# Reading 22 weight blocks as half the rows of 1024 columns instead of all rows of 512, with each product spread over two ring slots

## The chip, the cores and the metric

One core of a Trainium2 chip (trn2). The metric is the device time in microseconds of one run of the whole kernel. TensorE multiplies matrices, VectorE and ScalarE do elementwise work, GpSimd issues the indirect reads (gathers), SyncE (SP) issues the weight reads.

## What is computed

Two transformer blocks on 256 tokens of width 1024, in f32. The first block has two layers; a layer is a token mixer (mLSTM in layer 0, latent attention, MLA, in layer 1), a product-key expert layer ("PEER"), and a gated embedding. Cut to what matters:

```python
for i in range(2):
    x = layer_norm(ALPHA * x + mix(x), ln_g[i, 0], ln_b[i, 0])     # MLA ends in  o @ w_out
    x = layer_norm(ALPHA * x + peer_ffn(x, peer_w_q[i], ...), ln_g[i, 1], ln_b[i, 1])
    x = x + sigmoid(x @ ple_w_gate[i]) * (p[i] @ ple_w_proj[i])

def peer_ffn(x, w_q, sub_keys, u, v):      # per token: 8 heads, top 16 of 128 x 128 experts
    q = (x @ w_q).reshape(T, 8, 2, 128)
    s = einsum('thcd,hcnd->thcn', q, sub_keys)
    ... top 16 of each half, top 16 of their sums -> expert_idx, gates
    act = gelu(einsum('thkd,td->thk', u[expert_idx], x))
    return einsum('thk,thkd->td', gates * act, v[expert_idx])
```

So each token reads 128 rows of 4 KB from `u` and 128 from `v`, per layer. The second block (attention, convolution, a gated recurrence, a feed-forward of 2816, again a gated embedding) comes after and has no experts.

## The kernel before, in words

**Passes.** The expert rows are gathered by 128 tokens at a time: one indirect read fetches row c of each of 128 tokens, 512 KB. There are 8 passes of 128 such gathers, in the order layer, token tile, table: pass 0 is layer 0, tile 0, `u`; pass 1 the same with `v`; and so on to pass 7. The rows land in a ring of 12 slots (`ROWS`, `SLOTS`), and gather n waits until the row 12 before it has been used. In a `u` pass VectorE uses every row (`use_row`, L914). In a `v` pass VectorE adds up four rows of every eight (L918), rows 0 to 3, 8 to 11, 16 to 19, and TensorE the other four (`pe_share`, L936 on, with a diagonal matrix of gates that ScalarE builds in `act_share`, L954, into four buffers). A pass never stops: everything else of the kernel's middle runs beside it, and VectorE's code puts `gather_some(k)`, "use k rows now", between its own steps. GpSimd does nothing but issue gathers (L869).

**What runs beside which pass.** Layer 1 for tile 0 (embedding of layer 0, MLA, routing) runs beside passes 2 and 3, that for tile 1 beside 4 and 5, layer 1's embedding of tile 0 beside 6. Routing (`peer_route`) finds the expert numbers: keys are transposed, the tile's queries `x @ w_q` (2048 columns) are made in four blocks of 512 columns (`e` = 0 to 3: 4 x 8 matmuls of 128 columns by 128 tokens), ScalarE copies each out (`QP`), and scores of group g (4 matmuls) follow from queries of block g. VectorE then picks (`picks`): per group it does two rows, waits for the group's scores, and takes the best 16 of four lists with some rows between; afterwards `best_pairs` for either half of the heads writes `IDX` (L1142), the numbers by which the next pass gathers. In layer 1, `pe_share` blocks of six TensorE rows lie between the query blocks: share 0 to 6, block 0, share 6 to 12, block 1, scores 0, share 12 to 18, block 2, scores 1, share 18 to 24, block 3, scores 2, share 24 to 30, scores 3, and the rest of the pass. VectorE enters with four rows done in the phase before (`weigh`), then does 10 and 2 before it first waits for scores.

**Weights.** `stream` lists all weight blocks in order of use; SP walks it (`store_and_load`, L526 to L550). There are three ring slots of 2 MB (`ring`), five after the gathers. SP issues block n when block n-3's last reader has signalled, which `weight_read` notes down; the order of loads is thus fixed. A block is as a rule 512 columns by all 8 row blocks of 128: on each partition 8 runs of 2 KB. TensorE waits for a block (`landed`), then makes the products that need it. `embed` (gate products `g0`, `g1`, 512 columns each), `mla` (output products `m0`, `m1`) and `peer_route` are the users that the change touches.

**PSUM banks.** Six banks for results; `job` hands them out in turn, `bank_ready` and `bank_free` are their semaphores. During a routing two are held for TensorE's row sums (`accA`, `accB`), four rotate.

Of the kernel before, what the change touches and what calls it, by code (L numbers as in the profile page):

```python
# [97 lines left out]
def build(nc, a, consts, cwhere, scratch, out):  # L98
    ctx = ExitStack()
    with ctx:  # L100
# [98 lines left out]
        def enter_cols(key, w, edges):  # L199
            for i in range(len(edges) - 1):  # L200
                enter(f"{key}{i}", cols(w, edges[i], edges[i + 1]))

        w_in = a["a_w_in"][0]
        for key, c0, c1 in (("a_gate", 2048, 2064), ("a_q", 0, 512), ("a_k", 512, 1024), ("a_v0", 1024, 1536),
# [4 lines left out]
        def enter_route(l, tag):  # L209
            enter(f"keys{tag}", a["peer_sub_keys"][l].rearrange("h c n d -> n (h c) d"))  # L210
            enter_cols(f"peer_q{tag}_", a["peer_w_q"][l], [0, 512, 1024, 1536, 2048])

        def enter_ple(l, tag):
            enter(f"ple_proj{tag}", cols(a["ple_w_proj"][l], 0, D))
            enter_cols(f"ple_gate{tag}_", a["ple_w_gate"][l], [0, 512, 1024])

        def enter_mla(tt):
            enter(f"kv_down{tt}", cols(a["kv_w_down"], 0, KVR + ROPE))
            enter(f"dq{tt}", cols(a["b_w_dq"][0], 0, QR))
            enter(f"kv_up{tt}", cols(a["kv_w_up"], 0, 2048))  # L220
            enter_cols(f"uq{tt}", a["b_w_uq"][0], [0, 768, 1536])
            enter_cols(f"b_out{tt}", a["b_w_out"][0], [0, 512, 1024])

# [20 lines left out]
        enter("ple2_proj", cols(a["ple_w_proj_2"][0], 0, D))  # L244
        enter_cols("ple2_gate", a["ple_w_gate_2"][0], [0, 512, 1024])

# [16 lines left out]
        def weight_read(key, name):  # L263

            released[place[key]] = jobs[name]

# [39 lines left out]
        def pe_rows(pe, w, name, lhs, tt, c0, n):  # L306

            b = job(name)
            if turn(name) > 1:
                pe.wait_ge(bank_free(name), turn(name) - 1)  # L310
            k = w.shape[1]
            for i in range(k):
                last = mul(b[:, 0:n], lhs[:, i, tt * P:(tt + 1) * P], w[:, i, c0:c0 + n], i == 0, i == k - 1)
            last.then_inc(bank_ready(name), 1)
            return last

        def pe_colpair(pe, w, name, rhs, starts, m=P, t=slice(0, T)):
# [203 lines left out]
        def store_and_load(block):  # L521

            @block.sync
            def _(sp):
# [4 lines left out]
                for n, ap in enumerate(stream):  # L529
# [11 lines left out]
                    if before:  # L541
                        i, use = released[before[-1]]
                        sp.wait_ge(sems[f"bank_ready{i}"], use)
# [506 lines left out]
        def peer_route(block, st, l, tiles, tag):  # L1050
# [124 lines left out]
            if l == 0:  # L1175
                later["scores"] = lambda: [scores(1, g) for g in range(4)]
                later["picks"] = lambda: picks(1)

            @block.tensor
            def _(pe):  # L1180
# [14 lines left out]
                if l == 1:  # L1195
                    pe_share_begin(beside)
                for e in range(5):
                    if l == 1:
                        pe_share(beside, 6 * e, 6 * e + 6)
# [12 lines left out]
                if l == 1:  # L1212
                    pe_share(beside, 30)

            @block.scalar
            def _(act):
# [7 lines left out]
                for e in range(4):  # L1224
                    if l == 1:
                        act_share(beside, 6 * e, 6 * e + 6)
                    for i in range(len(tiles)):
# [21 lines left out]
        def embed(block, st, src, gate_key, proj_key, which, before=None, tiles=BOTH):  # L1249
# [8 lines left out]
            def _(pe):  # L1258
# [19 lines left out]
                for name in [f"xt{tt}{g}" for tt in tiles for g in range(2)]:  # L1278
                    pe.wait_ge(bank_free(name), turn(name))
                for cb in range(2):  # L1280
                    pe.wait_ge(*landed(f"{gate_key}{cb}"))
                    w = slot_of(f"{gate_key}{cb}")
                    for tt in tiles:
                        pe_rows(PE, w, f"g{cb}{tt}", XT, tt, 0, 512)
                    weight_read(f"{gate_key}{cb}", f"g{cb}{tiles[-1]}")

# [41 lines left out]
        def mla(block, st, tt, KNT, VM, KRT):  # L1328
# [27 lines left out]
            def _(pe):  # L1356
# [90 lines left out]
                for g in range(2):  # L1447
                    pe.wait_ge(bank_free(f"yt{tt}{g}"), turn(f"yt{tt}{g}"))
                for cb in range(2):
                    pe.wait_ge(*landed(f"b_out{tt}{cb}"))  # L1450
                    w = slot_of(f"b_out{tt}{cb}")
                    pe_rows(PE, w, f"m{cb}{tt}", XT, tt, 0, 512)
                    weight_read(f"b_out{tt}{cb}", f"m{cb}{tt}")
                pe_vector("g10", "b_lng")
# [960 lines left out]
```

## Time and profile before

| | |
|---|---|
| median of 3 runs | 2457.5 us (2451.4 to 2459.43) |
| the profiled execution | 2447.25 us, span 2445.4 us |
| TensorE busy | 1631.4 us, 67% |
| VectorE busy | 1361.8 us, 56% |
| ScalarE busy | 312.1 us, 13% |
| GpSimd busy | 988.2 us, 40% |
| moved by DMA | 694.37 MB, 284 GB/s over the span |
| gathers' queue (q0) | 148576 packets, 540.09 MB, 57.9% of 16 engines' span |
| SP's queue (q1) | 80706 packets, 153.22 MB, 17.5% |

The gathers run from about 298 to 1870 us. A table by stage (columns: stretch, length, busy us and instructions of each engine, granted TensorE clock, DMA share, GB/s) shows which engine is full in which stage; the orders of time of single engines show what each waited for. In these, the columns are start, duration, engine, line and operation, out<-in, count, and in brackets the idle time before it with what ended it. A matmul in f32 has two records.

### The profile page before, as it was taken

The numbers are of one execution on the slowest core, as the hardware profiler recorded it, in microseconds if no ns is written. First come the engines' busy times: TensorE is split into PE (matmuls) and PEld (weight loads), VectorE is DVE, ScalarE is ACT, GpSimd is POOL, SyncE is SP. The second block draws the span as 40 slices with busy tenths as digits, with TensorE's granted clock in tenths as the row PEclk, the third lists the DMA queues.
The fourth block names the chain that finished last, engine by engine and source line by source line (L and its number), as shares of the span: only waits on it lengthen the run. The fifth ranks groups of instructions, "written<-read, shape, count | busy, mean of one in ns | idle before, by whom it ended". The sixth has DMA issues, their size and how long they took to land. (4 is left out here: it accounts for less than half of the span.)

```text
span 2445.4 us, 16839 instructions
## 1 busy us (share of the span) xinstructions
PE 1631.4 (67%) x5324; PEld 993.5 (41%) x5324; DVE 1361.8 (56%) x2980; ACT 312.1 (13%) x756; POOL 988.2 (40%) x1049
## 2 busy tenths in 40 slices
PE   8989400067747549775755886301777998999997
PEld 6556300033315326322533532100323677778743
DVE  0132698868588864778786487898444154210002
ACT  1111000011112111111211011100111222110002
POOL 0000176666665555665555566666663000000000
PEclk9869755588977669986867997655988985699998
DMA  7304299999999999999999999999996761023421
GB/s 246 115 1 155 98 384 367 376 340 357 375 397 404 399 383 372 377 367 394 398 404 366 362 362 378 384 409 391 364 363 235 213 220 35 34 104 121 174 84 52
DMA packets 229369, 694.37 MB, mean 284 GB/s; under 512 B 21102, under 2 KB 35133, under 8 KB 228642
## 3 DMA queue, kind: packets, MB, share of 16 engines
q0 software_dynamic: 148576, 540.09, 57.9%
q1 hardware_dynamic: 80706, 153.22, 17.5%
q8 instruction: 43, 0.70, 0.1%
q14 instruction: 44, 0.36, 0.0%
HBM read 690.61 MB, written 2.62 MB: 283 GB/s over the span
## 5 line engine op out<-in xcount | busy, mean ns | idle before, releaser
L271 PE MATMUL bank<-ROWS,DG 128*128 128x512 f32 (+1 forms) x1032 | 513.2, 655 | 286.8 <-issue 185.6
L869 POOL DMA_INDIRECT ROWS<-in_peer_u,IDX x512 | 484.2, 946 | 435.7 <-DVE ROWS L914 175.9
L914 DVE SCALAR_TENSOR_TENSOR ROWS<-ROWS,XP 128x1024 f32<-128x1024 f32 x512 | 599.9, 1215 | 33.7 <-issue 31.6
L869 POOL DMA_INDIRECT ROWS<-in_peer_v,IDX x512 | 487.3, 952 | 303.5 <-issue 130.6
L271 PEld LDWEIGHTS bank<-ROWS,DG 128*128 128x128 f32 x1032 | 211.2, 211 | 582.1 <-issue 454.5
L918 DVE SCALAR_TENSOR_TENSOR XP<-ROWS,GATE,XP 128x1024 f32<-128x1024 f32 x252 | 323.4, 1283 | 189.0 <-DMA ROWS<-in_peer_v,IDX 163.8
L271 PE MATMUL bank<-XT,ring 128*128 128x256 f32 (+2 forms) x1488 | 284.9, 350 | 19.5 <-issue 16.9
L271 PEld LDWEIGHTS bank<-XT,ring 128*128 128x128 f32 (+1 forms) x1488 | 248.8, 194 | 55.8 <-issue 28.4
L271 PE MATMUL bank<-ring,XT 128*128 128x512 f32 (+6 forms) x608 | 236.2, 550 | 28.8 <-issue 25.9
L354 POOL TENSOR_TENSOR stat<-stat,CN 128x2 f32<-128x2 f32 x5 | 3.5, 705 | 494.1 <-DVE stat L443 446.6
L271 PEld LDWEIGHTS bank<-ring,XT 128*128 128x128 f32 x608 | 116.5, 205 | 143.9 <-issue 134.7
L271 PE MATMUL bank<-KEYT,QP 128*128 128x128 f32 x128 | 21.3, 327 | 225.1 <-issue 225.0
L954 ACT ACTIVATE DG<-CN,GATE 128x128 f32<-128x128 f32 x256 | 94.7, 398 | 481.0 <-PE bank L271 245.6
L271 PEld LDWEIGHTS bank<-KEYT,QP 128*128 128x128 f32 x128 | 20.6, 243 | 226.5 <-issue 226.4
L2306 DVE TENSOR_TENSOR FT<-bank,SGF 128x256 f32<-128x256 f32 x22 | 9.3, 425 | 146.3 <-ACT SGF L2295 146.3
L1079 DVE MAX8 TV<-bank 128x8 f32<-128x128 f32 x64 | 14.2, 284 | 120.2 <-PE bank L271 119.4
L271 PE MATMUL bank<-XT,ROWS 128*128 128x256 f32 x352 | 77.4, 379 | 0.0
L271 PEld LDWEIGHTS bank<-XT,ROWS 128*128 128x128 f32 x352 | 66.8, 190 | 9.0
L1188 PE MATMUL bank<-CN,ring 128*128 128x128 f32 x48 | 10.9, 423 | 85.8 <-issue 81.9
L354 POOL TENSOR_TENSOR VR<-VR,CN 128x2 f32<-128x2 f32 x8 | 5.6, 698 | 150.6 <-DVE VR L807 150.6
L271 PE MATMUL bank<-VEC,CN 13*128 13x512 f32 x84 | 49.3, 731 | 16.0 <-DVEq L459 8.8
L271 PE MATMUL bank<-ring,FT 128*128 128x512 f32 x120 | 51.8, 592 | 0.0
(354 smaller groups left out, 1518.6 us busy)
## 6 DMA issues: line engine op xcount, KB each, us to landing
ring<-in_peer_w_q SPq DMA_DIRECT2D x12, 2048.0 KB
ring<-in_ple_w_gate SPq DMA_DIRECT2D x9, 2048.0 KB
ring<-in_a_w_in SPq DMA_DIRECT2D x6, 2048.0 KB
ROWS<-in_peer_u,IDX POOLq DMA_INDIRECT x512
ROWS<-in_peer_v,IDX POOLq DMA_INDIRECT x512
ring<-in_b_w_out SPq DMA_DIRECT2D x4, 2048.0 KB
ring<-in_ffn_w_gate SPq DMA_DIRECT2D x3, 2048.0 KB
ring<-in_ffn_w_up SPq DMA_DIRECT2D x3, 2048.0 KB
```

The source lines that it names most:

```text
L271: return mm(out_, lhsT, rhs, start=start, stop=stop, skip_group_check=True)
L354: G.tensor_tensor(cells, cells, CN[:, at:at + cells.shape[1]], ALU.pow).then_inc(*tick(name_out))
L869: G.indirect_dma_start(ROWBUF[slot(n, c)][:, :], None, tables[table], bass.IndirectOffsetOnAxis(IDX[:, tt, c:c + 1], axis=0)).then_inc(row ...
L914: V.scalar_tensor_tensor(row, row, 1.0, XP[:, :], ALU.mult, ALU.mult, accum_out=ACTV[:, tt, c:c + 1]).then_inc(row_used, 1)
L918: V.scalar_tensor_tensor(XP[:, :], row, gate, XP[:, :], ALU.mult, ALU.add).then_inc(row_used, 1)
L954: A.activation(DG[tensor_used(n, x) % DIAGS][:, :], ident, ACT.Copy, scale=GATE[:, tt, c:c + 1]).then_inc(diag_ready, 1)
L1079: V.max(vals[:, k, at:at + 8], source(k)).then_inc(*tick("dve_step"))
L1188: last = tr(b[:, j * P:(j + 1) * P], w[:, 4 * g + j, :], ident)
L2306: V.tensor_tensor(FT[:, f, :], b[:, T:2 * T], SG[f % 2][:, :], ALU.mult).then_inc(bank_free(f"gu{f}"), 1)
```

## The change

A helper `enter_deep` puts 1024 columns by four row blocks into a slot: on each partition 4 runs of 4 KB, the same 2 MB. Two such blocks (row blocks 0 to 3, then 4 to 7) take the place of two blocks of 512 columns, for the embedding gates (all five embeddings), the attention output and layer 1's queries. A product of 512 columns now adds up over both slots: `pe_rows_deep` takes all its banks at the start, does the first half of every product, signals `half_read` to SP, then does the second half. In the routing of layer 1 (`route_with_share`) queries 0 and 1 are made together over two slots, then 2 and 3; scores of groups 0 and 1 come after the third query block and scores 2 and 3 after share 24 to 30; ScalarE builds twelve diagonals between copies, not six. Layer 0's routing stays as it is.

```diff
+        def enter_deep(key, w, c0):
+            for half in range(2):
+                enter(f"{key}{half}", cols(w, c0, c0 + 1024)[:, half * KD // 2:(half + 1) * KD // 2, :])
...
-            enter_cols(f"peer_q{tag}_", a["peer_w_q"][l], [0, 512, 1024, 1536, 2048])
+            if l == 0:
+                enter_cols(f"peer_q{tag}_", a["peer_w_q"][l], [0, 512, 1024, 1536, 2048])
+            else:
+                for x in range(2):
+                    enter_deep(f"peer_q{tag}_{x}", a["peer_w_q"][l], x * 1024)
...
-            enter_cols(f"ple_gate{tag}_", a["ple_w_gate"][l], [0, 512, 1024])
+            enter_deep(f"ple_gate{tag}_", a["ple_w_gate"][l], 0)
...
-            enter_cols(f"b_out{tt}", a["b_w_out"][0], [0, 512, 1024])
+            enter_deep(f"b_out{tt}", a["b_w_out"][0], 0)
...
-        enter_cols("ple2_gate", a["ple_w_gate_2"][0], [0, 512, 1024])
+        enter_deep("ple2_gate", a["ple_w_gate_2"][0], 0)
...
+        def pe_rows_deep(pe, key, tag, lhs, tiles):
+
+            names = [f"{tag}{cb}{tt}" for tt in tiles for cb in range(2)]
+            for name in names:
+                job(name)
+                if turn(name) > 1:
+                    pe.wait_ge(bank_free(name), turn(name) - 1)
+            for half in range(2):
+                pe.wait_ge(*landed(f"{key}{half}"))
+                w = slot_of(f"{key}{half}")
+                for tt in tiles:
+                    for cb in range(2):
+                        name = f"{tag}{cb}{tt}"
+                        for k in range(KD // 2):
+                            x = half * KD // 2 + k
+                            last = mul(result(name)[:, :], lhs[:, x, tt * P:(tt + 1) * P], w[:, k, cb * 512:cb * 512 + 512], x == 0, x == KD - 1)
+                        if half == 1:
+                            last.then_inc(bank_ready(name), 1)
+                if half == 0:
+                    last.then_inc(*tick("half_read"))
+                    released[place[f"{key}0"]] = now("half_read")
+            weight_read(f"{key}1", names[-1])
...
+            def route_with_share():
...
+                pe_share_begin(beside)
+                for e in range(4):
+                    pe_share(beside, 6 * e, 6 * e + 6)
+                    x, half = divmod(e, 2)
+                    names = [f"q{2 * x}0", f"q{2 * x + 1}0"]
...
+                    PE.wait_ge(*landed(key))
+                    w = slot_of(key)
+                    for i, name in enumerate(names):
+                        for j in range(4):
+                            for k in range(KD // 2):
+                                y = half * KD // 2 + k
+                                last = mul(result(name)[:, j * P:(j + 1) * P], w[:, k, (4 * i + j) * P:(4 * i + j + 1) * P], XT[:, y, t],
+                                           (y, j) == (0, 0), y == KD - 1)
...
+                    if e == 2:
+                        score_groups((0, 1))
+                pe_share(beside, 24, 30)
+                score_groups((2, 3))
+                pe_share(beside, 30)
...
-                    if l == 1:
-                        act_share(beside, 6 * e, 6 * e + 6)
+                    if l == 1 and e % 2 == 0:
+                        act_share(beside, 6 * e, 6 * e + 12)
```

## Rows read from the trace of the kernel before

**Rows 1.** Busy time by stretch: stretch, length, PE, PEld, DVE, ACT, POOL, clock, DMA.

```profile
900.00:1000.00 100.00, 90.54 (x408) 59.02 (x407) 46.97 (x126) 12.65 (x34) 51.80 (x56) 0.95 0.97 361
1000.00:1080.00 80.00, 58.63 (x118) 23.52 (x116) 63.52 (x157) 11.28 (x30) 54.61 (x56) 0.91 0.98 371
1320.00:1420.00 100.00, 90.72 (x397) 58.79 (x396) 45.11 (x121) 12.25 (x33) 49.84 (x54) 0.92 0.95 350
1600.00:1680.00 80.00, 0.00 (x0) 0.00 (x0) 71.78 (x120) 0.26 (x1) 54.10 (x59) 0.50 1.03 409
```

**Rows 2.** Order of time, GpSimd, first routing of layer 1 and the next pass's start.

```profile
951.94 0.94 POOL L869 DMA_INDIRECT ROWS<-in_peer_v,IDX  x1 [0.30 <-issue]
...
989.74 0.94 POOL L869 DMA_INDIRECT ROWS<-in_peer_v,IDX  x1 [7.59 <-PE bank L271]
...
996.13 0.94 POOL L869 DMA_INDIRECT ROWS<-in_peer_v,IDX  x1 [0.30 <-issue]
...
1081.43 0.94 POOL L869 DMA_INDIRECT ROWS<-in_peer_u,IDX  x1 [0.30 <-issue]
```

**Rows 3.** Order of time, TensorE, first routing of layer 1.

```profile
943.39 10.47 PE L271 MATMUL bank<-ROWS,DG 128*128 128x512 f32 x24
953.69 7.57 PE L271 MATMUL bank<-XT,ring 128*128 128x128 f32 x64
961.10 1.06 PE L271 MATMUL bank<-KEYT,QP 128*128 128x128 f32 x8
...
972.71 6.00 PE L271 MATMUL bank<-XT,ring 128*128 128x128 f32 x52
...
985.80 1.91 PE L271 MATMUL bank<-KEYT,QP 128*128 128x128 f32 x8
987.51 10.54 PE L271 MATMUL bank<-ROWS,DG 128*128 128x512 f32 x24
```

**Rows 4.** Order of time, VectorE, first routing of layer 1 to the pass's end.

```profile
943.59 0.89 DVE L1079 MAX8 TV<-bank 128x8 f32<-128x128 f32 x4 [12.54 <-PE bank L271]
944.40 1.27 DVE L918 SCALAR_TENSOR_TENSOR XP<-ROWS,GATE,XP 128x1024 f32<-128x1024 f32 x1
...
946.65 1.27 DVE L918 SCALAR_TENSOR_TENSOR XP<-ROWS,GATE,XP 128x1024 f32<-128x1024 f32 x1
...
987.75 0.89 DVE L1079 MAX8 TV<-bank 128x8 f32<-128x128 f32 x4 [12.79 <-PE bank L271]
...
998.97 0.89 DVE L1079 MAX8 TV<-bank 128x8 f32<-128x128 f32 x4
...
1044.46 0.18 DVE L1142 TENSOR_SCALAR IDX<-EX 128x64 int32<-128x64 f32 x1
...
1086.87 1.22 DVE L966 SCALAR_TENSOR_TENSOR Y<-X,XP 128x1024 f32<-128x1024 f32 x1
```

**Rows 5.** Order of time, VectorE and ScalarE, second routing of layer 1.

```profile
1363.86 0.89 DVE L1079 MAX8 TV<-bank 128x8 f32<-128x128 f32 x4 [12.68 <-PE bank L271]
...
1382.81 0.60 ACT L301 ACTIVATE QP<-bank 128x512 f32<-128x512 f32 x1 [13.71 <-PE bank L271]
```

**Rows 6.** DMA over 20 us: all and q1 at 1200; q1 at 1250; q1 at 1540.

```profile
DMA packets 3016, 7.70 MB, mean 385 GB/s; under 512 B 129, under 2 KB 129, under 8 KB 3015
q1 hardware_dynamic: 2051, 4.14, 56.3%
...
q1 hardware_dynamic: 1154, 2.34, 31.2%
...
q1 hardware_dynamic: 272, 1.05, 13.4%
```

**Rows 7.** Order of time, VectorE and GpSimd, third embedding (pass 6).

```profile
1562.43 0.69 DVE L1319 TENSOR_TENSOR PW<-PW,SG 128x512 f32<-128x512 f32 x1 [3.70 <-issue]
...
1573.06 0.69 DVE L1319 TENSOR_TENSOR PW<-PW,SG 128x512 f32<-128x512 f32 x1 [5.37 <-ACT SG L1304]
...
1575.16 1.67 POOL L869 DMA_INDIRECT ROWS<-in_peer_u,IDX  x1 [5.95 <-DVE ROWS L914]
```

More of the change, by code:

```diff
@@ L263, in weight_read @@
         def weight_read(key, name):
-            released[place[key]] = jobs[name]
+            released[place[key]] = (bank_ready(name), turn(name))
         mm, tr = nc.tensor.matmul, nc.tensor.transpose
@@ L541, in _ @@
                     if before:
-                        i, use = released[before[-1]]
-                        sp.wait_ge(sems[f"bank_ready{i}"], use)
+                        sp.wait_ge(*released[before[-1]])
                     elif n >= RING:
@@ L1177, in peer_route, with score_groups @@
                 later["picks"] = lambda: picks(1)
+            def route_with_share():
+                def score_groups(groups):
+                    for g in groups:
+                        PE.wait_ge(bank_free(f"kt{g}"), turn(f"kt{g}"))
+                        PE.wait_ge(bank_free(f"q{g}0"), turn(f"q{g}0"))
+                        scores(tiles[0], g)
+                pe_share_begin(beside)
[3 more added lines that the diff above has]
+                    names = [f"q{2 * x}0", f"q{2 * x + 1}0"]
+                    if half == 0:
+                        for name in names:
+                            job(name)
+                            if turn(name) > 1:
+                                PE.wait_ge(bank_free(name), turn(name) - 1)
+                    key = f"peer_q{tag}_{x}{half}"
+                    PE.wait_ge(*landed(key))
[6 more added lines that the diff above has]
+                                           (y, j) == (0, 0), y == KD - 1)
+                        if half == 1:
+                            last.then_inc(bank_ready(name), 1)
+                    if half == 0:
+                        last.then_inc(*tick("half_read"))
+                        released[place[key]] = now("half_read")
+                    else:
+                        weight_read(key, names[1])
+                    if e == 2:
[3 more added lines that the diff above has]
+                pe_share(beside, 30)
             @block.tensor
@@ L1195, in _ @@
                 if l == 1:
-                    pe_share_begin(beside)
+                    route_with_share()
+                    return
                 for e in range(5):
-                    if l == 1:
-                        pe_share(beside, 6 * e, 6 * e + 6)
                     if e < 4:
@@ L1211, in _ @@
                         scores(tiles[0], g)
-                if l == 1:
-                    pe_share(beside, 30)
             @block.scalar
@@ L1224, in _ @@
                 for e in range(4):
-                    if l == 1:
-                        act_share(beside, 6 * e, 6 * e + 6)
+                    if l == 1 and e % 2 == 0:
+                        act_share(beside, 6 * e, 6 * e + 12)
                     for i in range(len(tiles)):
@@ L1279, in _ @@
                     pe.wait_ge(bank_free(name), turn(name))
[L1280 to L1285, printed above, removed]
+                pe_rows_deep(PE, gate_key, "g", XT, tiles)
             @block.scalar
@@ L1448, in _ @@
                     pe.wait_ge(bank_free(f"yt{tt}{g}"), turn(f"yt{tt}{g}"))
[L1449 to L1453, printed above, removed]
+                pe_rows_deep(PE, f"b_out{tt}", "m", XT, (tt,))
                 pe_vector("g10", "b_lng")
```

## The prediction

> **What bounds the kernel now.** Start with the stage view, the table of busy time in chosen stretches [rows 1]. In the middle of the kernel, some 1570 us of the span, 1024 gathers of 512 KB fetch expert rows: half for "u" passes, in which VectorE uses every row, half for "v" passes, in which TensorE takes four rows of every eight. In a pure u stretch GpSimd issues 59 gathers in 80 us and the DMA moves 409 GB/s at a share of 1.03. Next come the two routing stretches of layer 1, which lie beside v passes: there the DMA moves 361 and 350 GB/s, TensorE is busy 90.54 and 90.72 of 100 us, VectorE only 46.97 and 45.11, and 56 and 54 gathers are issued where 100/1.245 = 80 would fit. The stretch right after moves 371 GB/s, with VectorE at 63.52 of 80. So two limits alternate: bytes in the u passes, TensorE with the releases of row slots in routing.
>
> GpSimd's own order of time shows this [rows 2]: one gather each 0.94 + 0.30 us, and, at each block of TensorE rows, a halt of 5 to 8 us until TensorE has used a row and so freed its slot. TensorE's order of time gives the routing stage as a strict series [rows 3]: six rows (10.5 us), 32 products (7.6 us in 64 records), six rows, 32 products, scores of group 0, and so on. Of the four product blocks the second and fourth take 13 us: their last records come singly, with gaps of 1.1 us that nothing in the profile explains. VectorE's view [rows 4] is of what waits for it: 12.54 us for the scores of group 0, 12.79 us for group 2; the scores of group 3 come without a wait. The second route repeats this, 12.68 us of waiting ahead of group 0 [rows 5].
>
> **The change, part by part.** The sum is made against the profiled execution, 2447.25 us, of which 2445.4 is the span. It is 10.25 us below the median of 2457.5, so the sum's difference is added to the median at the end. This kernel's measurement can tell 0.3%, 7.4 us, from no change.
>
> *Longer runs in HBM.* 22 transfers of 2 MB (8 for embedding gates of the first block and 2 of the last stage, 4 for attention output, 8 for layer 1's queries) are read in runs of 4 KB in place of 2 KB. 20 of them are issued or used beside gathers; the first two gate loads land before these start. The trace holds both sizes [rows 6]. 2 KB runs: 2.34 MB in 31.2% of 20 us is 375 GB/s, and 4.14 MB in 56.3% is 368. 4 KB runs (the embedding projection, 1024 columns already, 272 packets for 1.05 MB): 392 GB/s in 13.4% of 20 us. A 2.1 MB load thus takes 5.6 or 5.7 us of all engines at the short run, 5.35 at the long: 0.3 us less. Ten loads lie in u passes bound by bytes (4 of attention output, the first two query loads of each route, 2 of the last gate), 3 us; for the other ten, in stretches bound by something else, I take half, 1.5 us. Sum -5 us rounded. Bounds: 0 where bytes never bind, and -12, if the whole drop from 409 [rows 1] to 385 GB/s over 20 us beside two loads [rows 6], 1.2 us or 0.6 a load, vanished for all 20. The number of DMA instructions on SP, their order and the slot that each waits for stay the same: the first half of a pair is released when its last reader is through, after as many products as before.
>
> The row says that the longer run is worth 5%. The Trainium skill (DMA: Bandwidth & Descriptors, section on why small descriptors are slow) gives a fixed overhead of about three cycles a packet beside one cycle per 32 bytes, 67 for 2 KB against 131 for 4 KB, or 2.2%. By that rule the term would be under half as large, -2 us, and the sum 3 us worse.
>
> *Routing.* TensorE's work is the same: 4 x 32 products, 4 x 4 scores. What moves is the scores of group 0: before they follow the second product block, now the third, since queries 0 to 3 are only whole after two half loads and the code puts scores of groups 0 and 1 after share 12 to 18 and the third block. Between lie six TensorE rows and one block: from 943.39 to 961.10, plus the scores themselves [rows 3]. Group 0 is ready at about 963 in place of 943.6, group 1 at 964 (before 962.2). What is queued behind VectorE's wait: its rows. By then it has used 16 of the pass (4 in weighing, 10 + 2 here), up to row 27. The next is row 32, and gather 44 needs its slot. Before, gather 44 was issued at 951.94 with no halt [rows 2]; now at about 963 + 0.9 + 1.3 = 965, 13 us late. Gathers 45 to 47 follow VectorE's rows, 2.3 us apart, and 47 lands near 976. TensorE's share 18 to 24 needs rows 44 to 47, so it ends at 977.7 instead of 972.7: 5 us.
> The fourth block takes 7.6 to 13.1 us, to 990.8 at most; ScalarE then copies two query banks, 0.60 us each [rows 5], before it builds the next diagonals (+0.6 here and once before, and -1.07 for each of the two shares which no longer wait for a copy: nothing). Share 24 to 30 ends at 1002, and groups 2 and 3 are ready at about 1004. VectorE waited for group 2 until 987.75 [rows 4]: 16 us later. Gather 68, issued at 996.13, needs row 56 out of group 2's work: 1004 + 0.9 + 1.3 = 1006.5, 10 us late. Without the gaps in the fourth block both are 5 us better.
> How much comes back before the pass ends? VectorE's last row group ends at 1086.87 [rows 4]. In the 80 us after 1000 VectorE is idle 16.5 us and GpSimd issues 56 of 64 possible, 10 us of room [rows 1]. Part of both is waiting for rows in flight, which a drained queue shortens; part (the "remote" and "issue" gaps) stays. Bounds: 0, all caught up, and +16 us. I take 8, the middle, as neither row is nearer. The indices for the next pass are not late: their first half was written at 1044.46 [rows 4], and the first gather by them went at 1081.43 [rows 2]. Two routes: +16 us, bounds 0 and +33.
>
> *Embedding gates.* Bank 0 is full after 12 of the 16 matmuls, not 8: 3.5 us later at 0.43 us a record, two a matmul; bank 1 as before. VectorE does four rows, 4 x 1.14 us, between the two. In the third embedding it waits 3.7 us for the first bank and 5.4 for the second, and GpSimd halts 5.95 us [rows 7]. The first bank's wait grows and the rows move behind it: between 0 and 4.6 us each in three embeddings beside gathers; in one of them both banks came together, so I take 1 us each, +3 us, bounds 0 and +14. In the last two embeddings and in attention output the last bank ends when it did; VectorE's 0.7 us on the first bank still fits into the 3.5 us between: 0.
>
> Sum: -5 + 16 + 3 = +14 us, on the profiled time 2461.3, on the median 2471.5.
>
> **The rivals.**
> *Caught up, and faster.* VectorE's late start costs nothing at the pass end, since 16.5 us of idle time and 8 unused gather issues wait behind it, and the late stretch finds an empty DMA queue; what is left is the gain of the longer runs, -4 to -11 us. For it: a v pass is bound by TensorE and bytes, and VectorE has only half of the rows. Against it: the 12-slot ring makes GpSimd halt with it, and the DMA can't store up work. It decides if gather 68 is at most 3 us late and the second half of the indices is still written near 1084. Then 2457.5 - 8 = 2449.5 us.
> *Cancelled.* 3 us a route, and the rest as above: +5 us, 2462.5.
> *All kept.* The full 16 us in both routes, and four rows held back in each embedding: 33 + 14 - 4 = +43 us, 2500 us. It decides if VectorE stays as late at the pass end as at the scores. GpSimd's halts ahead of TensorE's rows [rows 2] say that the ring has no store to give back; the idle time behind [rows 1] speaks against it.
> *The change doesn't do what it says*, packets staying at 2 KB: then -4 is missing, +19. The projection's 272 packets of 3.9 KB [rows 6] make it unlikely.
>
> **How the numbers follow.** Forecast case (+8 to +28 us) 0.45; all kept 0.12, with the packet case 0.03 in it; cancelled (within 7.4 us) 0.23; caught up and faster 0.20. Slower by over 0.3%: 0.57; within: 0.23; faster: 0.20. Range: from -10 us, the caught up case with all but its best end, to +33 us, most of the kept case: 2447 to 2491. Code moved by a few instructions may also shift the unexplained stall of the fourth block, 13.1 - 7.4 = 5.7 us [rows 3]; the range has room for one more or less.
>
> **What would show it.** Right: hardware-queue packets fall by 22 x 512 = 11264, from the 80706 of the page's queue table to about 69400; TensorE's series with scores of two groups together; VectorE's wait before group 0 near 32 us, no wait before group 1, some 16 before group 2; gather 44 some 13 us after the end of its predecessor; the distance from the first v gather to the first u gather of passes 3 and 5 longer by 5 to 16 us, u stretches unchanged or faster by 0.3 us a load. Wrong: a pass length that doesn't grow though VectorE waits longer (then the catch-up rival holds), u passes shorter by more than a few us (then packets matter more than their busy time says), or a shift in stretches where neither loads nor scores were touched.

## The result and the profile after

The changed kernel takes **2495.9 us** (median of 9 runs, 2489.2 to 2503.3), the kernel before 2453.4 us on the same chip (10 runs). The ratio is **1.0171**, 95% interval [1.0147, 1.0194]: 42.5 us slower. The profiled execution took 2499.23 us, its span is 2497.4 us. The direction was forecast; the size (+14 us, at most +33) was not. It is that of the rival *All kept* (+43), whose sum came out by luck as far as its terms go: it had 33 us from the routes and 14 from the gates, and measured are 43.3 us in the two passes beside which the routes lie (below).

Start with the same stage view as [rows 1], at the same place in the changed kernel (the windows lie up to 46 us later, as the kernel does). The first and third row are the two routing stages, the second is the rest of the v pass behind the first, the last is a pure u stretch.

```profile
900.00:1000.00 100.00, 81.19 (x354) 51.69 (x355) 35.61 (x85) 11.15 (x29) 44.93 (x48) 0.86 0.87 322
1040.00:1108.00 68.00, 50.51 (x96) 20.38 (x96) 54.11 (x124) 9.41 (x24) 47.12 (x47) 0.88 0.98 370
1350.00:1450.00 100.00, 81.75 (x364) 53.78 (x362) 34.77 (x84) 9.89 (x25) 44.54 (x48) 0.86 0.82 306
1646.00:1726.00 80.00, 0.00 (x0) 0.00 (x0) 72.70 (x122) 0.26 (x1) 55.00 (x59) 0.50 1.03 409
```

In routing every engine does less: TensorE 81 of 100 us (before 90.5), GpSimd 48 gathers (before 56 and 54), the DMA 322 and 306 GB/s (before 361 and 350). The stretch behind routing runs as it did, 370 GB/s against 371, and the u stretch too, 409 and 59 gathers in 80 us. So what routing loses is not made up behind it in these rows.

TensorE's order of time, first route, answers to [rows 3]. The share of six rows ahead of it began 3.6 us later than before (922.02 against 918.43), which comes from earlier stages and is to be taken off the times below.

```profile
959.18 7.31 PE L279 MATMUL bank<-XT,ring 128*128 128x128 f32 x64
966.33 1.95 PE L279 MATMUL bank<-KEYT,QP 128*128 128x128 f32 x16
968.12 3.60 PE L279 MATMUL bank<-ROWS,DG 128*128 128x512 f32 x8
975.33 8.64 PE L279 MATMUL bank<-ROWS,DG 128*128 128x512 f32 x16 [3.61 <-DMA ROWS<-in_peer_v,IDX]
983.80 5.14 PE L279 MATMUL bank<-XT,ring 128*128 128x128 f32 x44
...
999.20 0.37 PE L279 MATMUL bank<-XT,ring 128*128 128x128 f32 x1 [2.41 <-issue]
...
1001.31 3.14 PE L279 MATMUL bank<-XT,ring 128*128 128x128 f32 x13 [0.34 <-issue]
1005.51 12.33 PE L279 MATMUL bank<-ROWS,DG 128*128 128x512 f32 x24 [1.07 <-ACT DG L984]
1017.67 1.95 PE L279 MATMUL bank<-KEYT,QP 128*128 128x128 f32 x16
```

The scores come in twos (x16). Share 18 to 24 is broken by a wait for rows that are not there. The fourth block lasts from 983.80 to 1004.4, 20.6 us against 13.3 before. The share behind it takes 12.33 us against 10.54; the granted clock is 0.84 between 1005 and 1018, and was 0.97 between 987 and 998 before.

VectorE, answering to [rows 4]: its waits for scores, the first half of the next pass's indices, the end of the pass.

```profile
967.42 0.89 DVE L1109 MAX8 TV<-bank 128x8 f32<-128x128 f32 x4 [31.53 <-PE bank L279]
...
979.76 0.88 DVE L1109 MAX8 TV<-bank 128x8 f32<-128x128 f32 x4
...
1018.76 0.89 DVE L1109 MAX8 TV<-bank 128x8 f32<-128x128 f32 x4 [26.58 <-PE bank L279]
...
1076.93 0.18 DVE L1172 TENSOR_SCALAR IDX<-EX 128x64 int32<-128x64 f32 x1
...
1114.92 1.22 DVE L996 SCALAR_TENSOR_TENSOR Y<-X,XP 128x1024 f32<-128x1024 f32 x1
```

GpSimd, answering to [rows 2]. The halts of 12.65 and 6.70 us are new and name a row of VectorE. From 978.65 on it issues 16 gathers in one go, 1.24 us apart.

```profile
956.19 0.93 POOL L899 DMA_INDIRECT ROWS<-in_peer_v,IDX  x1 [0.78 <-PE bank L279]
969.77 0.93 POOL L899 DMA_INDIRECT ROWS<-in_peer_v,IDX  x1 [12.65 <-DVE XP L948]
...
978.65 0.94 POOL L899 DMA_INDIRECT ROWS<-in_peer_v,IDX  x1 [0.30 <-issue]
...
997.28 0.94 POOL L899 DMA_INDIRECT ROWS<-in_peer_v,IDX  x1 [0.30 <-issue]
1009.53 0.94 POOL L899 DMA_INDIRECT ROWS<-in_peer_v,IDX  x1 [11.30 <-PE bank L279]
...
1022.32 0.94 POOL L899 DMA_INDIRECT ROWS<-in_peer_v,IDX  x1 [6.70 <-DVE XP L948]
...
1109.48 0.94 POOL L899 DMA_INDIRECT ROWS<-in_peer_u,IDX  x1 [0.30 <-issue]
```

The first u gather comes at 1109.48, before at 1081.43: 28.05 us later, 24.5 of it from this route.

The prediction named one distance as a sign, from the first v gather to the first u gather of passes 3 and 5. Here are the ends that are not shown above, kernel before (870.22 and 1081.43 bound pass 3), then the changed kernel (875.35 and 1109.48):

```profile
870.22 0.94 POOL L869 DMA_INDIRECT ROWS<-in_peer_v,IDX  x1 [0.30 <-issue]
...
1290.92 0.93 POOL L869 DMA_INDIRECT ROWS<-in_peer_v,IDX  x1 [0.30 <-issue]
...
1503.74 0.94 POOL L869 DMA_INDIRECT ROWS<-in_peer_u,IDX  x1 [0.30 <-issue]
```

```profile
875.35 0.94 POOL L899 DMA_INDIRECT ROWS<-in_peer_v,IDX  x1 [0.31 <-issue]
...
1319.22 0.94 POOL L899 DMA_INDIRECT ROWS<-in_peer_v,IDX  x1 [0.31 <-issue]
...
1552.42 0.94 POOL L899 DMA_INDIRECT ROWS<-in_peer_u,IDX  x1 [0.30 <-issue]
```

Pass 3 takes 234.1 us in place of 211.2, pass 5 233.2 in place of 212.8: +22.9 and +20.4, together +43.3 us. The u pass between them takes 209.7 in place of 209.5. The two v passes hold as much as the medians differ by.

The page's queue table: the packets of SP's queue fell by 11264, from 80706 to 69442, as the longer runs say. Bytes are the same.

```profile
q0 software_dynamic: 148576, 540.09, 57.2%
q1 hardware_dynamic: 69442, 153.22, 16.8%
```

Third embedding, VectorE's waits for the gate banks and GpSimd's halt, answering to [rows 7]:

```profile
1615.66 0.69 DVE L1381 TENSOR_TENSOR PW<-PW,SG 128x512 f32<-128x512 f32 x1 [9.13 <-ACT SG L1366]
...
1620.83 0.69 DVE L1381 TENSOR_TENSOR PW<-PW,SG 128x512 f32<-128x512 f32 x1
```

```profile
1617.76 0.94 POOL L899 DMA_INDIRECT ROWS<-in_peer_u,IDX  x1 [5.94 <-DVE ROWS L944]
```

One wait of 9.13 us took the place of 3.70 + 5.37 = 9.07 us, and GpSimd halts 5.94 us as before (5.95). In the first and second embedding the wait for the first bank goes from 8.69 to 7.67 and from 8.24 to 9.17 us, GpSimd's halt from 5.53 to 7.17 and from 5.28 to 6.65 us.

### The profile page after: what moved, and what is told of

It is laid out like the page before. It is cut to its first block and busy times, and to the rows that moved or that the text cites. A ratio compares the mean times of both kernels' runs of the same rounds, so it can differ in the third digit from the quotient of the medians.

```text
span 2497.4 us, 16829 instructions
## 1 busy us (share of the span) xinstructions
PE 1650.1 (66%) x5324; PEld 1000.0 (40%) x5324; DVE 1359.9 (54%) x2980; ACT 315.0 (13%) x756; POOL 987.9 (40%) x1049
## 3 DMA queue, kind: packets, MB, share of 16 engines
q1 hardware_dynamic: 69442, 153.22, 16.8%
## 5 line engine op out<-in xcount | busy, mean ns | idle before, releaser
L279 PE MATMUL bank<-ROWS,DG 128*128 128x512 f32 (+1 forms) x1032 | 532.8, 675 | 300.9 <-DVEq L490 146.0
L279 PEld LDWEIGHTS bank<-ROWS,DG 128*128 128x128 f32 x1032 | 218.2, 218 | 608.9 <-issue 420.8
L279 PE MATMUL bank<-XT,ring 128*128 128x256 f32 (+2 forms) x1488 | 289.9, 354 | 28.8 <-issue 26.3
L1109 DVE MAX8 TV<-bank 128x8 f32<-128x128 f32 x64 | 14.2, 283 | 170.4 <-PE bank L279 170.3
L279 PE MATMUL bank<-VEC,CN 13*128 13x512 f32 x84 | 50.3, 742 | 12.8 <-DVEq L490 8.9
```

Of the source, the lines that this page charges most:

```text
L279: return mm(out_, lhsT, rhs, start=start, stop=stop, skip_group_check=True)
L1109: V.max(vals[:, k, at:at + 8], source(k)).then_inc(*tick("dve_step"))
```

## The experiments

The theory on seeing this: the scores of groups 0 and 2 come late, and the gathers that stand behind VectorE's wait are the whole loss. The rivals: the products over two ring slots cost something in the embeddings and in the attention output, or in the query blocks themselves (the fourth one above all). Differences below are medians against the kernel before on the same chip. That kernel takes 2451.8 to 2453.4 us on the first chips, but 2464.8 and 2462.3 on those of the runs on fewer rows, padding, earlier scores and spaced gathers; the times in these expectations count from 2453, so compare the differences.

**Which part of the change: four kernels.**

*Routing taken back* (embedding gates and attention output stay as changed).

```diff
-                for x in range(2):
-                    enter_deep(f"peer_q{tag}_{x}", a["peer_w_q"][l], x * 1024)
+            enter_cols(f"peer_q{tag}_", a["peer_w_q"][l], [0, 512, 1024, 1536, 2048])
```

> The changed kernel with layer 1's queries and routing put back as before (512 columns, scores one block behind); gates and attention output stay at 1024 columns over two slots. Theory 1 (the late scores in the two routes are the whole loss, about 20 us each): 2445 to 2456 us, within 0.3% of the kernel before or up to 8 us faster, by the longer runs. Rival 2 (products over two slots cost in the embeddings and the output): 2465 us or more.

Measured: 2456.9 us, +5.1, ratio 1.0016 [0.9997, 1.0035].

*Routing alone* (gates and output back at 512 columns, queries as changed).

```diff
-            enter_deep(f"ple_gate{tag}_", a["ple_w_gate"][l], 0)
+            enter_cols(f"ple_gate{tag}_", a["ple_w_gate"][l], [0, 512, 1024])
-            enter_deep(f"b_out{tt}", a["b_w_out"][0], 0)
+            enter_cols(f"b_out{tt}", a["b_w_out"][0], [0, 512, 1024])
```

> Only layer 1's queries deep and the routing changed; gates and output as before. Theory 1: 2490 to 2503 us, as the changed kernel or a few us above it. Rival 2: 2470 to 2480.

Measured: 2497.7 us, +45.8, 1.0195 [1.0178, 1.0213].

*The whole change, scores ahead of the share instead of behind the next block.*

```diff
                 for e in range(4):
+                    if e == 2:
+                        score_groups((0, 1))
                     pe_share(beside, 6 * e, 6 * e + 6)
...
-                    if e == 2:
-                        score_groups((0, 1))
-                pe_share(beside, 24, 30)
                 score_groups((2, 3))
+                pe_share(beside, 24, 30)
```

> The changed kernel with the scores of groups 0 and 1 ahead of share 12 to 18 in place of behind the third block, and those of groups 2 and 3 ahead of share 24 to 30. Layout and slots as in the changed kernel. Theory 1: VectorE gets group 0 about 18 us earlier and group 2 about 12 us earlier, both routes go back to their length before or below; 2440 to 2456 us. Rival 3 (the query products over two slots themselves cost, by a stall of TensorE in the fourth block): still 2475 us or more.

Measured: 2456.1 us, +4.2, 1.0022 [1.0009, 1.0035]. VectorE waits 12.5 and 12.8 us, as before the change.

*The kernel before, with nothing but the changed order of scores.*

```diff
-                    if e > 0:
-                        g = e - 1
+                    late = {2: (0, 1), 4: (2, 3)}
+                    for g in late.get(e, ()) if l == 1 else range(max(e - 1, 0), e):
```

> The kernel before, layout and slots untouched, with only the scores moved: groups 0 and 1 behind the third query block, 2 and 3 behind share 24 to 30. Theory 1: 2488 to 2502 us, the whole loss. Rivals 2 and 3: 2453 to 2465 us.

Measured: 2497.8 us, +46.0, 1.0202 [1.0173, 1.0231].

So the order of the scores alone makes the whole loss, in the old layout as in the new, and with it put right the new layout costs 0.09 to 0.35%. As an explanation of the 42.5 us the two rivals fall.

**Which of the two waits.** The kernel before with only group 0 late, then with only group 2 late (the same line with `{2: (0, 1), 3: (2,), 4: (3,)}` and `{1: (0,), 2: (1,), 4: (2, 3)}`).

> The kernel before, with only the scores of group 0 moved behind the third query block (groups 1, 2 and 3 where they were). Its wait grows from 12.5 to some 31 us, group 2's stays near 13 to 20. Theory 1: each late wait is paid on its own, so about half of the loss, +18 to +26 us of 44: 2470 to 2480. Rival (only the last wait of a route counts, since an earlier one is made up before it): +5 at most, 2458. Rival (the first one is all of it, since everything behind is shifted by it): +40, 2493.

> The kernel before, with only the scores of group 2 moved behind share 24 to 30 (groups 0, 1 and 3 where they were). Its wait grows from 12.8 to some 25 us. Theory 1: the other half, +18 to +26 us: 2470 to 2480. Rival (only the last wait counts): +40, 2493. Rival (the first one is all of it): +5 at most, 2458. If the two single moves together give clearly less than 44 us, part of the loss is only there when both are late.

Measured: 2482.9 us, +31.0, 1.0125 [1.0088, 1.0162], and 2476.4 us, +24.4, 1.0094 [1.0061, 1.0127]. Each wait is paid on its own, the first one dearer than was expected; together (+46.0 here, +42.5 in the change) they cost rather less than the sum of 55, but each single one is known to some 9 us only, so that a shortfall is not shown. Neither "only the last" nor "only the first" holds.

**Cover for the wait.** In the change, VectorE stands 31.5 us ahead of group 0 though rows 32 to 35 could be used in that time. One number lets it use them first:

```diff
-                gather_some(10)
+                gather_some(14 if l == 1 else 10)
                 picks(tiles[0])
```

> The changed kernel, with one number altered: in layer 1's routing VectorE does 14 gathered rows, not 10, ahead of its first wait for scores. The four extra rows (32 to 35 of the pass) are the ones whose slots gathers 44 to 47 wait for. Theory 1 (the late scores cost because rows stand behind VectorE's wait, and with them the slots): the wait before group 0 shrinks from 31.5 to some 24 us, GpSimd's halts of 12.65 and 6.70 us on VectorE's rows go, the fourth block's share starts on time, and at least a third of the 42 us comes back: 2465 to 2483. Rival A (the cost is the picks themselves, which end late and hold the pass's end): 2495, no change. Rival B (the fourth block's longer stall is a thing of its own): GpSimd's halts go, the stall stays at 20 us, and 5 to 10 us come back: 2486 to 2491.

Measured: 2462.5 us, +10.6, 1.0042 [1.0026, 1.0058]. Four rows bring back 32 us of 42.5, though group 0 is still taken at 963. The four rows are done when the wait of 20.53 us begins, at 942.5:

```profile
963.06 0.89 DVE L1109 MAX8 TV<-bank 128x8 f32<-128x128 f32 x4 [20.53 <-PE bank L279]
...
1003.42 0.89 DVE L1109 MAX8 TV<-bank 128x8 f32<-128x128 f32 x4 [14.72 <-PE bank L279]
```

GpSimd has no halt over 2 us that names a row of VectorE any more between 940 and 1030. Rival A (late picks are the cost) falls, and B, which allowed 5 to 10 us. The same number in the kernel before:

> The kernel before, with 14 rows in place of 10 ahead of the first wait for scores in layer 1's routing. Theory 1 says that rows done in the wait (12.5 us before group 0) are free: the wait shrinks by up to 5 us, group 0 is taken at the same time, VectorE is four rows ahead behind it, and 0 to 10 us are gained over the two routes: 2443 to 2453. Rival A (picks set the end): 2453, the same. Against both: rows 32 to 35 may land after the scores, then group 0 is taken later and the kernel is up to 5 us slower.

Measured: 2460.0 us, +8.0, 1.0041 [1.0022, 1.0060], against the theory, which had expected a gain. VectorE now meets row waits of 6 us between the picks. But read the two together: with 14 rows first the kernel costs 1.0042 with the scores of group 0 at 963 and 1.0041 with them at 943. With the rows done ahead of them, late scores cost no more in the kernel's time than the runs can tell, some 6 us. The two losses don't lie in the same place, though: in the traces the two v passes are 7.2 us longer with late scores and 2.0 us shorter with scores on time, where pass 4, a u pass, takes 215.8 us in place of 209.5. So up to 9 us may be the price of the lateness itself, against 43.3 without the rows. Why 14 rows cost the kernel before its 8 us isn't shown.

**The reverse: scores on time, fewer rows ahead of the wait** (`6` in place of `10`, kernel before).

> The kernel before, with 6 rows in place of 10 ahead of VectorE's first wait for scores in layer 1's routing; the scores come as before. Theory 1 (what a wait costs is the rows behind it, in whose slots gathers stand): rows 24 to 27 and 32 to 35 of the pass are now used behind the wait, gathers 36 to 39 halt for them, the share that needs these rows starts late, and the kernel is 10 to 30 us slower, 2463 to 2483, with scores no later than before. Rival (lateness of the picks alone counts): within 3 us of 2453.

Measured: 2482.5 us, +17.7, 1.0078 [1.0048, 1.0109]. Group 0 is taken at 942.67, no later than in the kernel before, though the share ahead of block 1 began 5.1 us later (923.56 for 918.43), and the loss is there all the same, with the changed kernel's mark on GpSimd's order of time:

```profile
942.67 0.89 DVE L1079 MAX8 TV<-bank 128x8 f32<-128x128 f32 x4 [23.86 <-PE bank L271]
...
945.02 0.94 POOL L869 DMA_INDIRECT ROWS<-in_peer_v,IDX  x1 [6.65 <-DVE XP L918]
```

**What the loss consists of.** The stage view of both routes, 900 to 1100 and 1320 to 1530, counts the gathers that GpSimd issued in them (the last count in brackets, x127 in the first line). Kernel before, then the changed kernel, each from its own trace:

```profile
900.00:1100.00 200.00, 164.46 (x551) 88.61 (x549) 126.81 (x310) 26.53 (x68) 121.43 (x127) 0.92 0.97 368
1320.00:1530.00 210.00, 169.00 (x552) 90.83 (x550) 132.18 (x319) 26.53 (x68) 123.83 (x131) 0.88 0.96 362
```

```profile
900.00:1100.00 200.00, 157.13 (x519) 85.39 (x520) 102.86 (x277) 26.53 (x68) 100.66 (x106) 0.86 0.87 322
1320.00:1530.00 210.00, 150.68 (x522) 85.74 (x523) 114.77 (x281) 26.63 (x66) 108.16 (x115) 0.83 0.88 330
```

Of 258 gathers 221 are left. At 1.24 us from one issue to the next, 37 missing ones are 46 us. The same count for the others, with the growth of passes 3 and 5 together and the length of the fourth query block in the first route. Counts and lengths are of one trace each, against the one trace of the kernel before, which is not from the slower chips; "measured" is the difference of medians.

| kernel | gathers in both stretches | missing x 1.24 us | passes 3 and 5 longer by | measured | fourth block |
|---|---|---|---|---|---|
| before | 127 + 131 | | | | 13.3 |
| scores ahead of the share | 128 + 132 | -2 | 0.2 | +4.2 | 13.3 |
| routing taken back | 126 + 131 | 1 | -2.6 | +5.1 | 13.5 |
| before, padded | 124 + 127 | 9 | 3.4 | -1.0 | 14.3 |
| before, 14 rows first | 124 + 126 | 10 | -2.0 | +8.0 | 14.9 |
| change, 14 rows first | 123 + 125 | 12 | 7.2 | +10.6 | 14.2 |
| before, scores early | 121 + 121 | 20 | 12.8 | +10.4 | 15.5 |
| before, scores early, 14 rows first | 116 + 119 | 29 | 17.3 | +15.4 | 15.4 |
| before, 6 rows first | 117 + 120 | 26 | 18.0 | +17.7 | 12.7 |
| before, group 2 late | 119 + 118 | 26 | 22.0 | +24.4 | 13.0 |
| before, group 0 late | 112 + 117 | 36 | 28.5 | +31.0 | 19.3 |
| routing alone | 112 + 113 | 41 | 38.8 | +45.8 | 19.3 |
| change | 106 + 115 | 46 | 43.3 | +42.5 | 20.6 |
| before, all late | 108 + 112 | 47 | 44.7 | +46.0 | 19.2 |

The missing gathers give the order in the main, and the size within 14 us. The length of the two passes gives it better, within 10 us for all and within 5 for all but three. The two kernels with spaced gathers, not in the table, fit as well (2.5 for +6.1, 39.0 for +41.2). Both counts say where the time goes, not why. The fourth block says neither: group 2 late costs 24 us with a block of 13.0.

**The stall in the query blocks.** First rival: a place in TensorE's instruction stream.

```diff
                 if l == 1:
+                    for _ in range(64):
+                        pe.wait_ge(S("ident_in"), 16)
                     pe_share_begin(beside)
```

> The kernel before, with 64 waits on TensorE ahead of layer 1's routing that are met already. Nothing else changes. If the stalls in the second and fourth query block (records that come singly, 1.1 us apart) belong to a place in TensorE's instruction stream, as with a refill of its instruction buffer, they move to other records, so that another block or a share has them, and the time moves by up to 10 us either way. If they belong to the data, the ring slot or the bank of blocks 1 and 3, they stay in these two blocks at 13 us each, and the time stays within 3 us of 2453.

Measured: 2463.8 us, -1.0, 1.0000 [0.9984, 1.0016]; second and fourth block 13.1 and 14.3 us, with the single records from the 54th and 48th record on (before from the 52nd and 53rd). 64 instructions more moved nothing to another block. Next, the gathers spaced out, in the kernel before and in the changed one:

```diff
                         issue(n, c)
+                        if n in (3, 5) and 24 <= c < 80:
+                            G.memset(PAD[:, :], 0.0).then_inc(*tick("spaced"))
+                            G.wait_ge(*now("spaced"))
```

> The kernel before, with a small memset of an unused tile and a wait for it behind each of GpSimd's gathers 24 to 79 of layer 1's v passes, so that a run of gathers in one go is issued more slowly (1.24 us apart before, some 1.5 to 1.8 now). In every kernel so far the stall of a query block (records one by one) starts 10 to 11 us after GpSimd began to issue gathers back to back and ends 3 to 4 us after the last of them. Theory S (the stall comes of gathers issued faster than the DMA moves them): the second and fourth block shrink from 13 us towards 7.6; time between 2443 and 2458, since each gather is also issued later. Rival (the stall belongs to these blocks): they stay at 13 us, and the kernel is slower by what the gathers lose, 2455 to 2475.

> The changed kernel with the same spacing of gathers. Theory S: its fourth block, 20.6 us, shrinks by 8 to 13 us, and since that stall is what turned 16 us of lateness into 20 a route, 5 to 20 us come back: 2475 to 2490. Rival: the fourth block stays near 20 us and the time at 2490 to 2510.

Measured: 2468.4 us, +6.1, 1.0026 [1.0008, 1.0043], and 2503.4 us, +41.2, 1.0176 [1.0158, 1.0194]. The spaced kernel before, GpSimd's order of time, and under it TensorE's fourth block:

```profile
968.63 0.95 POOL L870 DMA_INDIRECT ROWS<-in_peer_v,IDX  x1 [0.27 <-POOL PAD L883]
969.58 0.17 POOL L883 MEMSET PAD<- 128x64 f32 x1
970.01 0.95 POOL L870 DMA_INDIRECT ROWS<-in_peer_v,IDX  x1 [0.27 <-POOL PAD L883]
```

```profile
969.02 7.45 PE L271 MATMUL bank<-XT,ring 128*128 128x128 f32 x64
```

Gathers 1.38 us apart instead of 1.24, and the block runs through in 7.5 us; the second block takes 7.3 us. In the changed kernel the fourth block falls from 20.6 to 12.0 us. So the pace of the gathers, and not the place or the data of these blocks, decides whether they stall. But neither kernel is faster for it: passes 3 and 5 together are longer than in the kernel before by 2.5 and 39.0 us, and the change costs 41.2 us with its stall cut by 8.6 us in the first route. The half of theory S that promised time is wrong. What takes the stall's place in the spaced kernel before is on record: the third block takes 9.1 us for 7.6, the scores of group 2 come in three pieces (976.31 to 979.28), ScalarE starts its copy only at 982.03, with a wait of 19.27 us put down to "remote", and TensorE waits 3.78 us for ScalarE's diagonal before the next share. From share 6 to 12 to share 24 to 30 the series takes 78.8 us in place of 79.6.

**Looking for a version that beats both.** Scores one block *earlier* than in the kernel before, alone and with 14 rows first:

```diff
                         pe_share(beside, 6 * e, 6 * e + 6)
+                        if e > 0:
+                            score_group(e - 1)
...
-                    if e > 0:
-                        g = e - 1
+                    if e > 0 and l == 0:
+                        score_group(e - 1)
```

> The kernel before, with layer 1's scores of each group one product block earlier: behind the share of six rows, ahead of the next query block, where their queries have been copied already. TensorE's work is the same. The scores of group 0 come near 930 in place of 943.6, those of group 2 near 974 in place of 987.8. If VectorE's waits (12.5 and 12.8 us a route) are still a cost in the kernel before, they fall to under 2 us and 5 to 20 us are gained over two routes: 2433 to 2447. Rival, which the kernel with four more rows ahead of the wait speaks for (it removed 10 us of the wait and gained nothing): GpSimd's halts on TensorE's rows bound the stage once VectorE's rows are in time, and the time stays within 5 us: 2447 to 2457.

> The kernel before, with the earlier scores of the run beside it and 14 rows in place of 10 ahead of the first wait. The rows 32 to 35 land after the scores are there, so group 0 is taken some 10 us later than it could be: 5 to 15 us slower than the run with early scores alone, 2450 to 2465.

Measured: 2475.1 us, +10.4, 1.0049 [1.0028, 1.0069], and 2480.1 us, +15.4, 1.0068 [1.0046, 1.0090]. VectorE's waits for scores are all 2 us or less, and the kernel is slower, which neither theory had. Waits for rows took their place on VectorE, 7.74, 5.50 and 12.26 us in the first route. TensorE's series shows where:

```profile
946.96 10.54 PE L271 MATMUL bank<-ROWS,DG 128*128 128x512 f32 x24 [1.07 <-ACT DG L954]
...
995.46 10.54 PE L271 MATMUL bank<-ROWS,DG 128*128 128x512 f32 x24 [1.07 <-ACT DG L954]
```

In the kernel before, the scores stand between a query block and the next share and hide ScalarE's copy and first diagonal [rows 3]; taken away, 1.07 us of waiting opens ahead of each share. Blocks two to four take 15.1, 8.3 and 15.5 us against 13.2, 7.6 and 13.3. From share 6 to 12 to share 24 to 30 the series is 6.8 us longer. The new waits make up 3.0 us of that; the rest is in the longer blocks, less the scores, which take 1.05 us a group here. What lengthens the blocks was not tested. No kernel tried here beats the one before.

## Why the prediction was wrong in size

**Right.** The direction; the packets; scores in twos; the VectorE wait before group 0 (32 forecast, 31.53 measured) and none before group 1; group 0 ready at 963 (966.33 + 1.1, less the 3.6 us offset, is 963.8); gather 44 some 13 us after its predecessor (969.77 against 956.19); TensorE's share late, though by 7.5 us and not 5 (its end at 983.8 - 3.6 = 980.2, against 972.7 before); the u stretches unchanged. The wait before group 2 was put at some 16 us and is 26.58.

**The step that failed** is "How much comes back before the pass ends? ... I take 8, the middle", that is, 8 us a route left of a delay of 16. Both numbers failed: the delay was larger, and next to nothing of it came back. Passes 3 and 5 are longer by 22.9 and 20.4 us, where the forecast allowed 5 to 16. The pass's end is 24.5 us late in the first route; SP issues the three reads of the embedding projection that lie in and behind the routes at 942.02, 1362.14 and 1538.32 before, at 945.53, 1389.95 and 1584.90 after, so the two distances between them, each with most of a route in it, grow by 24.3 and 18.8 us, where 8 each was the forecast and 16 the bound. Two things were wrong in it.

(1) The bound itself: it was the lateness of group 2, forecast as 16 us, and group 2 came 31.0 - 3.6 = 27.4 us late, since TensorE waited for rows (7.5 us for the 5 forecast), the fourth block grew by 7.3 us, where the prediction had "7.6 to 13.1 us", and the share behind it took 1.8 us more at the lower granted clock. The three excesses, 2.5 + 7.3 + 1.8 us, account for the 11.4 us within 0.2. That the longer block is part of the loss isn't shown: with the gathers spaced it is 12.0 us and the kernel 41.2 us slower all the same.

(2) The room. The text set VectorE's 16.5 idle us and eight unused gather issues behind routing against the delay. They were no room: gathers 72 to 127 of pass 3 take 79.1 us before (1001.12 to 1080.17) and 78.1 in the changed kernel (1030.15 to 1108.22), so 1.0 us came back. The row that it used gives a likely reason: the DMA's share there is 0.98 [rows 1], and in the changed kernel the stretch again moves 370 GB/s at 0.98. The most that any row shows is 1.03, with 59 gathers in 80 us, so of the eight unused issues at most three, 4 us, were room. A gather not issued in routing is then a gather more behind it, at nearly the same rate. No run tests this, and GpSimd has short halts of other kinds in that stretch. The prediction had the thought in its words ("the DMA can't store up work"), but only as an argument against the rival *Caught up*; a delay kept in full had a chance of 0.12.

Small slips in the sum change nothing: the forecast takes -5 us for the longer runs and three of the rivals -4, and two shares were said to have waited 1.07 us each for a copy before, where the trace has that ahead of share 6 to 12 only, and 0.17 us ahead of share 18 to 24.

**The mechanism was right**, a wait with rows queued behind it and slots behind these, and the experiments show it from three sides: moving nothing but the scores in the kernel before costs 46.0 us, more rows ahead of the wait give 32 us of the 42.5 back, and fewer rows ahead of it lose 17.7 us with punctual scores.

**Longer runs in HBM, -5 us**: the price of one load was right, the gain in the kernel's time is not there. In 50 us around the first two output loads (1180 to 1230), kernel before, then the one with routing taken back:

```profile
DMA packets 6594, 19.79 MB, mean 396 GB/s; under 512 B 487, under 2 KB 487, under 8 KB 6593
...
q0 software_dynamic: 3985, 14.53, 74.5%
q1 hardware_dynamic: 2608, 5.24, 28.6%
```

```profile
DMA packets 5652, 20.02 MB, mean 400 GB/s; under 512 B 510, under 2 KB 510, under 8 KB 5651
...
q0 software_dynamic: 4044, 14.73, 75.4%
q1 hardware_dynamic: 1607, 5.27, 27.2%
```

5.24 MB took 14.3 us of all engines, 366 GB/s; now 5.27 MB take 13.6 us, 388 GB/s, or 0.3 us less per 2.1 MB, as forecast, and the whole queue moves 1% more in this stretch. The end of the kernel does not show it: +5.1 us [-0.7 to +8.6] with fourteen of the loads long, and +4.2 [+2.2 to +8.6] with all of them, the scores in their place: slower, if anything. Where these few us go was not traced. The forecast also counted 20 loads beside gathers; it is 18, as the last gate's two come after them. The Trainium skill (DMA: Bandwidth & Descriptors, section on why small descriptors are slow) would give 2.2% less time for the longer run, an estimate from its three cycles a packet; here the busy time per byte fell by 5%, so the measurement decides, and in the kernel's time neither figure can be seen.

**Embedding gates, +3 us**: in the third embedding 0. The first bank's wait took over the second's, 9.13 us for 9.07, with GpSimd's halt unchanged. In the first two GpSimd's halts are 1.6 and 1.4 us longer, which together is the forecast's size; whether the kernel pays them isn't shown.

**The profiled pair** differs by 52 us and the medians by 42.5: the profiled run of before stands 6.1 us under its median, that of after 3.3 us over. 3.5 us of the difference lie before the first route. The change does touch one embedding and one attention output there, but pass 2, 214.9 us after and 207.5 before, takes 212.9 us also in the kernel in which nothing but the scores moved, so single stage differences of some 5 us are no finding.

## What to carry to other kernels

When a change makes one engine wait longer, count what is queued behind the wait and which slots these hold; the lateness of the awaited result may be the small part (10.6 us of 42.5 were left here once four rows went ahead of the wait). Idle time of that engine in the next stage is room only if the rest of the stage has room too; here the DMA stood at 0.98 and 1.0 us came back of 8 counted on. And an instruction in the "wrong" place may be cover: the scores between a product block and a share hid a copy on another engine, and moving them earlier cost 10.4 us, of which the uncovered waits are a part.

## What was not expected of the hardware

TensorE's records of 128x128 products come singly or in small groups, with gaps of up to 1.1 us in the first route of the kernel before and up to 2.4 us in that of the changed one, while GpSimd issues gathers of 512 KB in a run without pause, 1.24 us apart. In the kernel before the singles begin 11 us after the run does (923.6 to 935, 967.5 to 978.7) and end 3 to 4 us after its last gather; in the change 10.7 us after 978.65 and 4.0 us after 997.28. With 0.14 us more between gathers the second and fourth block have none of them, 7.3 and 7.5 us for 13.2 and 13.3, though gaps of up to 0.8 us then appear in the third block and in the scores behind the fourth. The products of 128x512 of the shares between the blocks show no such gaps, but these shares lie in the first 11 us of a run, where the small products have none either. What TensorE lacks in these gaps is open. That it is its instructions, fetched behind the gathers, was argued and not shown: padding the stream by 64 instructions left the stall in its block, and the DMA view, which lists instruction packets as queues of their own (q8 and q14), has none of them from 972 to 990 in the kernel before and none from 984.5 to 1012 in the changed one, while a stall begins and ends in either.
